# The last feed-forward layer with tokens stationary and weight rows moving

## The diff under test

In the last feed-forward layer the normalised input h is computed (VectorE multiplies by 1/rms, ScalarE adds the shift into an F32R high half, VectorE makes the low half), and its 128x128 tiles become the stationary operand. The input weights are taken in 11 blocks of four 128x1024 tiles; ScalarE and VectorE split each block into F32R halves in four quarters, and three products with 512 moving columns are made per k tile. The sums then have tokens on the partitions. After SiLU and gating, each block's 256 hidden columns are transposed on TensorE (after the third k tile of the next block), copied back, and are stationary for two times two fp32 products of 512 moving columns of the output weights. At the end the 1024 output columns are transposed back in eight products, and residual, final norm and store follow. Loads of the first four input and three output blocks are placed among the ring loads of the earlier tail; the output weights are fetched in runs of 256 columns (1 KB) in place of up to 1024 columns (4 KB).

```diff
--- before.py
+++ after.py
@@ -311,7 +311,7 @@
+            xw, yw = at("x_own", 120, [P, KD, W]), at("s5_y_own", 188.5, [P, KD, W])
             env.update(ring=ring, ring_landed=ring_landed, xw=xw, yw=yw, two=env["two"])
...
@@ -2427,6 +2427,218 @@
+class LastFFN:
+    BLOCKS = F // (2 * P)
+    QUARTERS = 4
+    GROUPS, LAST = 4, 3
+    SUMS = 3
+    LANDED = 32
...
+    def __init__(self, a, env, used, sems, acc, total, xw, hw, gw, xn, sq, rstd, idle):
+        at = env["at"]
+        self.a, self.env, self.acc, self.total = a, env, acc, total
+        self.xw, self.hw, self.gw, self.xn, self.sq, self.rstd, self.idle = xw, hw, gw, xn, sq, rstd, idle
+        self.w_in = at("last_w_in", 124.25, [P, self.GROUPS, 4, KD * P])
+        self.w_out = at("last_w_out", 32, [P, self.LAST, KD, 2 * P])
+        self.wH, self.wL = (at(f"last_w{n}", kib, [P, self.QUARTERS, 2, BANK], F32R) for n, kib in (("H", 56), ("L", 72)))
+        self.hH, self.hL = (at(f"last_h{n}", kib, [P, KD, P], F32R) for n, kib in (("H", 193), ("L", 197)))
+        self.y = at("last_y", 188.5, [P, D])
+        self.gated, self.silu = at("last_gated", 201, [P, 2, 2, P]), at("last_silu", 203, [P, 2, 2, P])
+        landed, stream = env["tile_landed"], env["stream"]
+        self.in_landed, self.out_landed = landed[0:self.GROUPS], landed[self.GROUPS:self.GROUPS + self.LAST]
+        self.hi, self.lo, self.split = stream.hi, stream.lo, stream.tiles
+        self.used, self.before = used
+        act_sem, dve_sem, pe_sem = sems
+        BLOCKS = range(self.BLOCKS)
+        self.A = Steps(act_sem, [f"hi{k}" for k in range(KD)] + [f"silu{b}" for b in BLOCKS] + ["y0", "square0", "square1", "root"], FT)
+        self.V = Steps(dve_sem, ["scaled0"] + [x for k in range(1, KD) for x in (f"scaled{k}", f"lo{k - 1}")] + [f"lo{KD - 1}"]
...
+    def load_in(self, sp, b):
+        for i in range(2):
+            sp.dma_start(self.w_in[:, b % self.GROUPS, 2 * i:2 * i + 2, :],
+                         self.a["w_ffn_in_2"][1, 4 * b + 2 * i:4 * b + 2 * i + 2].rearrange("t p k -> p t k")).then_inc(self.in_landed[b % self.GROUPS], 16)
+            yield
+    def load_out(self, sp, b):
+        sp.dma_start(self.w_out[:, b % self.LAST, :, :],
+                     self.a["w_ffn_out_2"][1][:, :, 2 * b * P:2 * (b + 1) * P].rearrange("m p c -> p m c")).then_inc(self.out_landed[b % self.LAST], 16)
+    def sp_ahead(self, sp):
+        for b in range(self.GROUPS):
+            yield from self.load_in(sp, b)
+            if b < self.LAST:
+                self.load_out(sp, b)
+                yield
+    def sp_rest(self, sp):
+        for b in range(self.LAST, self.BLOCKS):
+            if b + 1 < self.BLOCKS:
+                sp.wait_ge(self.lo, self.split + self.QUARTERS * (b + 2 - self.GROUPS))
+                for _ in self.load_in(sp, b + 1):
+                    pass
+            sp.wait_ge(*self.T.after(f"weighted{b - self.LAST}"))
+            self.load_out(sp, b)
+    def raw(self, n):
+        b, q = n // self.QUARTERS, n % self.QUARTERS
+        return self.w_in[:, b % self.GROUPS, :, 2 * q * P:2 * (q + 1) * P].rearrange("p t (k c) -> p k t c", c=P)
+    def part(self, w, n):
+        return w[:, n % self.QUARTERS, :, :].rearrange("p k (t c) -> p k t c", c=P)
+    def split_hi(self, act, n):
+        b = n // self.QUARTERS
+        if b == self.BLOCKS:
+            return
+        act.wait_ge(self.in_landed[b % self.GROUPS], self.LANDED + 32 * (b // self.GROUPS + 1))
+        if n >= self.QUARTERS:
+            act.wait_ge(self.used, self.before + n - self.QUARTERS + 1)
+        act.activation(self.part(self.wH, n), self.raw(n), ACT.Copy).then_inc(self.hi, 1)
+    def split_lo(self, dve, n):
+        if n // self.QUARTERS == self.BLOCKS:
+            return
+        dve.wait_ge(self.hi, self.split + n + 1)
+        dve.tensor_tensor(self.part(self.wL, n), self.raw(n), self.part(self.wH, n).bitcast(F32), ALU.subtract).then_inc(self.lo, 1)
+    def sums(self, b, q):
+        return self.acc[b % self.SUMS][:, :].rearrange("p (j q c) -> p q j c", j=2, q=2)[:, q]
+    def turned(self, b):
+        return self.acc[5][:, b % 2 * 2 * P:(b % 2 + 1) * 2 * P]
+    def pe(self, pe):
+        acc, hH, hL, wH, wL = self.acc, self.hH, self.hL, self.wH, self.wL
+        y = (acc[3], acc[4])
+        def turn(b):
+            pe.wait_ge(*self.V.after(f"gated{b}"))
+            if b >= 2:
+                pe.wait_ge(*self.V.after(f"copied{b - 2}"))
+            for j in range(2):
+                last = pe.transpose(self.turned(b)[:, j * P:(j + 1) * P], self.gated[:, b % 2, j, :], self.env["ident"][:, :])
+            last.then_inc(self.T.sem, 1)
+        def weigh(b):
+            pe.wait_ge(self.out_landed[b % self.LAST], self.LANDED + 16 * (b // self.LAST + 1))
+            pe.wait_ge(*self.V.after(f"copied{b}"))
+            for half in range(2):
+                for j in range(2):
+                    last = pe.matmul(y[half][:, :].rearrange("p (m c) -> p m c", c=P), self.gw[:, 2 * b + j, 0:P],
+                                     self.w_out[:, b % self.LAST, half * 4:half * 4 + 4, j * P:(j + 1) * P],
+                                     start=(b == 0 and j == 0), stop=(b == self.BLOCKS - 1 and j == 1))
+                if half or b == self.BLOCKS - 1:
+                    last.then_inc(self.T.sem, 1)
+        for b in range(self.BLOCKS):
+            if b >= self.SUMS:
+                pe.wait_ge(*self.V.after(f"gated{b - self.SUMS}"))
+            for k in range(KD):
+                n = self.QUARTERS * b + k // 2
+                if not b:
+                    pe.wait_ge(*self.V.after(f"lo{k}"))
+                if not k % 2:
+                    pe.wait_ge(self.lo, self.split + n + 1)
+                for h, w in ((hH, wH), (hH, wL), (hL, wH)):
+                    last = pe.matmul(acc[b % self.SUMS][:, :], h[:, k, :], w[:, n % self.QUARTERS, k % 2, :],
+                                     start=(k == 0 and h is hH and w is wH), stop=(k == KD - 1 and h is hL))
+                if k % 2:
+                    last.then_inc(self.used, 1)
+                if b and k == 2:
+                    turn(b - 1)
+            if b:
+                weigh(b - 1)
+        turn(self.BLOCKS - 1)
+        weigh(self.BLOCKS - 1)
+        for i, done in enumerate((self.A.after("y0"), self.V.after("y1"))):
+            pe.wait_ge(*done)
+            for m in range(4):
+                last = pe.transpose(acc[i][:, m * P:(m + 1) * P], self.y[:, (4 * i + m) * P:(4 * i + m + 1) * P], self.env["ident"][:, :])
+            last.then_inc(self.T.sem, 1)
+        for m in range(KD):
+            pe.wait_ge(*self.A.after(f"square{m // 4}"))
+            last = pe.matmul(self.total[:, HALO:W], self.env["ones"][:, :], self.sq[:, m, HALO:W], start=(m == 0), stop=(m == KD - 1))
+        last.then_inc(self.T.sem, 1)
+    def act(self, act):
+        s0 = 48 + 3 * KD
+        mods, eps = self.env["mods"], self.env["eps"]
+        for k in range(KD):
+            act.wait_ge(*self.V.after(f"scaled{k}"))
+            act.activation(self.hH[:, k, :], self.hw[:, k, HALO:W], ACT.Identity, bias=mods[:, s0 + k:s0 + k + 1]).then_inc(self.A.sem, 1)
+        for b in range(self.BLOCKS + 1):
+            if b:
+                act.wait_ge(self.used, self.before + self.QUARTERS * b)
+                if b >= 3:
+                    act.wait_ge(*self.V.after(f"gated{b - 3}"))
+                act.activation(self.silu[:, (b - 1) % 2, :, :], self.sums(b - 1, 0), ACT.Silu).then_inc(self.A.sem, 1)
+            if b < self.BLOCKS:
+                for q in range(self.QUARTERS):
+                    self.split_hi(act, self.QUARTERS * (b + 1) + q)
+        act.activation(self.idle[:, :], eps[:, 0:1], ACT.Sqrt)
+        act.wait_ge(*self.T.after("half"))
+        act.activation(self.y[:, 0:BANK], self.acc[3][:, :], ACT.Copy).then_inc(self.A.sem, 1)
+        for i in range(2):
+            act.wait_ge(*self.V.after(f"x{4 * i + 3}"))
+            act.activation(self.sq[:, 4 * i:4 * i + 4, HALO:W], self.xw[:, 4 * i:4 * i + 4, HALO:W], ACT.Square).then_inc(self.A.sem, 1)
+        act.wait_ge(*self.T.after("total"))
+        act.activation(self.rstd[:, HALO:W], self.total[:, HALO:W], ACT.Sqrt, scale=1.0 / D, bias=eps[:, 0:1]).then_inc(self.A.sem, 1)
+    def dve(self, dve):
+        s0, g0 = 48 + 3 * KD, 48 + 5 * KD
+        mods, c_ = self.env["mods"], self.env["c_"]
+        own = slice(HALO, W)
+        for k in range(KD + 1):
+            if k < KD:
+                dve.tensor_tensor(self.hw[:, k, own], self.hw[:, k, own], self.rstd[:, own], ALU.mult).then_inc(self.V.sem, 1)
+            if k:
+                dve.wait_ge(*self.A.after(f"hi{k - 1}"))
+                dve.scalar_tensor_tensor(out=self.hL[:, k - 1, :], in0=self.hw[:, k - 1, own], scalar=mods[:, s0 + k - 1:s0 + k],
+                                         in1=self.hH[:, k - 1, :].bitcast(F32), op0=ALU.add, op1=ALU.subtract).then_inc(self.V.sem, 1)
+        def gated(b):
```

(109 more changed lines are left out.)

## The program it belongs to

```
def rms_norm(x, g):
    x32 = x.astype(jnp.float32)
    y = x32 * lax.rsqrt(jnp.mean(x32 * x32, axis=-1, keepdims=True) + RMS_EPS)
    return (y * g.astype(jnp.float32)).astype(x.dtype)

def swiglu(h, w_in, w_out):
    g, u = jnp.split(h @ w_in, 2, axis=-1)
    return (jax.nn.silu(g) * u) @ w_out

def second_block(x, c, ...):
    c_act = jax.nn.silu(c)
    for i in range(2):                                   # D = 1024, FFN_HIDDEN = 2816, 1024 tokens
        mods = c_act @ w_ada[i] + b_ada[i]
        sh1, sc1, g1, sh2, sc2, g2 = [m[:, None, :] for m in jnp.split(mods, 6, axis=-1)]
        h = modulate(rms_norm(x, norm1_g[i]), sh1, sc1)
        mix = s5_mixer(h, ...) if i == 0 else short_conv_mixer(h, ...)
        x = x + g1 * mix
        h = modulate(rms_norm(x, norm2_g[i]), sh2, sc2)
        x = x + g2 * swiglu(h, w_ffn_in[i], w_ffn_out[i])
    return rms_norm(x, final_g)
```

## Baseline

| | |
|---|---|
| time, 2 runs | 1539.44 us median (1519.74 to 1559.15) |
| the profiled execution's own time | 1406.62 us |
| its span, slowest core | 1404.8 us (cores: 1384.5 to 1404.8) |
| last feed-forward layer, from its first matmul | about 1277 us |
| last matmul of its output sums | about 1396.8 us |
| mean granted TensorE clock, 1100 to 1380 us | 1.00 |
| split of 128x1024 weights in the first block | high half on ScalarE 1056 ns, low half on VectorE 1224 ns |

### One profiled run, no edit

How to read it: one execution, slowest core, us unless ns; L and a number is a source line. 1 busy time by engine, 2 the same in 40 slices (tenths; PEclk the granted TensorE clock), 3 DMA queues, 4 the chain that set the end, 5 groups by cost and what they waited for, 6 DMA issues and landing times. The chain is left out here.

```text
span 1404.8 us, 20376 instructions; the slowest of 8 cores (1384.5 to 1404.8 us)
## 1 busy us (share of the span) xinstructions
PE 1265.7 (90%) x8082; PEld 1072.0 (76%) x8082; DVE 773.7 (55%) x1561; ACT 508.4 (36%) x1007; POOL 81.5 (6%) x155
## 2 busy tenths in 40 slices
PE   5799999899987879999998789995878999999997
PEld 4677775677775657777766568884768999999997
DVE  3777873345686588787886366654781221252210
ACT  5622334555453234555465442228102211102111
POOL 0000000000000202222221100001000000000000
PEclk9999999899998999999999989997989999999999
DMA  7475650223556202322213485546995888888884
GB/s 226 133 219 162 223 184 16 91 75 106 197 181 227 71 30 71 104 65 79 79 50 93 121 293 181 169 145 226 260 356 164 283 291 280 292 294 279 298 282 156
DMA packets 79034, 247.77 MB, mean 176 GB/s; under 512 B 10198, under 2 KB 22358, under 8 KB 76760
## 3 DMA queue, kind: packets, MB, share of 16 engines
q1 hardware_dynamic: 69084, 216.04, 47.9%
q0 software_dynamic: 9856, 30.42, 7.0%
HBM read 222.83 MB, written 27.79 MB: 178 GB/s over the span
## 5 line engine op out<-in xcount | busy, mean ns | idle before, releaser
L233 PE MATMUL half<-hH,wH 128*128 128x512 f32 x576 | 241.4, 419 | 13.8 <-ACTq L589 4.8
L233 PE MATMUL half<-hH,wL 128*128 128x512 f32 x576 | 230.6, 400 | 0.0
L233 PE MATMUL half<-hL,wH 128*128 128x512 f32 x576 | 230.3, 400 | 0.0
L2590 PE MATMUL tail_acc<-tail_h,tail_ring 128*128 128x131 f32 (+1 forms) x1792 | 202.0, 274 | 0.0
L2590 PEld LDWEIGHTS tail_acc<-tail_h,tail_ring 128*128 128x128 f32 x1792 | 201.5, 190 | 0.0
L233 PEld LDWEIGHTS half<-hH,wH 128*128 128x128 f32 x576 | 111.9, 194 | 42.0 <-issue 19.0
L233 PEld LDWEIGHTS half<-hH,wL 128*128 128x128 f32 x576 | 111.4, 193 | 25.2
L233 PEld LDWEIGHTS half<-hL,wH 128*128 128x128 f32 x576 | 111.9, 194 | 22.4 <-issue 1.2
L2552 DVE TENSOR_TENSOR tail_scaled<-tail_acc,tail_rstd 128x131 f32<-128x131 f32 (+3 forms) x112 | 32.9, 294 | 126.1 <-PE tail_acc L2590 125.4
L2590 PE MATMUL tail_acc<-tail_g,tail_ring 128*128 128x128 f32 (+1 forms) x832 | 96.4, 275 | 0.0
L2590 PEld LDWEIGHTS tail_acc<-tail_g,tail_ring 128*128 128x128 f32 x832 | 94.7, 191 | 0.0
(11 more groups left out here) (389 smaller groups left out, 2161.7 us busy)
## 6 DMA issues: line engine op xcount, KB each, us to landing
tail_ring<-in_w_ffn_in SPq DMA_DIRECT2D x88, 512.0 KB, 4.8
y_mlstm<-in_w_ada SPq DMA_DIRECT2D x42, 512.0 KB, 6.3
w_stage<-in_w_in SPq DMA_DIRECT2D x36, 512.0 KB, 4.2
tail_ring<-in_w_ffn_out SPq DMA_DIRECT2D x32, 512.0 KB, 5.2
y_mem<-in_w_ada SPq DMA_DIRECT2D x30, 512.0 KB, 5.3
out_w_ada<-in_w_ada SPq DMA_DIRECT2D x24, 512.0 KB, 4.9
tail_ring<-in_conv_w_in SPq DMA_DIRECT2D x24, 512.0 KB, 5.1
tail_ring<-in_ssm_w_out SPq DMA_DIRECT2D x16, 512.0 KB, 11.3
```

Source lines behind the costliest of these rows:

```text
L233: last = pe.matmul(bank(n, c0, c1), w[:, b, k * P:(k + 1) * P], s["rhs"](x, k)[:, c0:c1], start=(k == 0 and w is self.wH and x == 0), stop ...
L2590: last = pe.matmul(acc[t % NACC][:, s["c0"]:c1], ring[:, n % RING, j * P:(j + 1) * P], s["rhs"][:, k, s["c0"]:c1], start=(k == 0), stop=(k ...
```

## Forecast, written ahead of the run

TensorE was taken to bound the kernel where the change acts; 14 us less steady work against longer serial ends gave a net gain near 6 us, stalls cost 3: 1539 - 6 + 3, about 1536 us, range 1505 to 1564.

## Timing with the edit

Slower: a run takes 1.7% more time than it did.

The changed kernel takes 1440.74 us in the median of 11 runs (1427.22 to 1505.51), the kernel before 1410.47 us in the median of 10 runs. The ratio is 1.0166, with a 95% interval of 1.0119 to 1.0213: about 23 us slower. Some executions of either kernel are disturbed (the cores of a die show a lower granted clock and the time is longer): the two runs of before that the prediction started from were such, so its 1539 us was too high a base, and the ratio compares the undisturbed ones alone, which is why it isn't the quotient of the two medians.

A forecast was written before the change was run, and what follows sets the result against it.

The forecast's parts named there:

- the price of the prefetch: Earlier tail: 11 MB of loads within 107 us need about 390 GB/s; 0 to 16 us of stalls, 3 likely.
- The base: Whole kernel before the change: 1539 us, from two runs that differ by 39 us, to which the terms were added.
- The new layer's products: Last layer: TensorE's steady part falls by 14 us to 104 us, with F32R products 61, fp32 output products 38, transposes 5.
- Splits hidden: Last layer: splitting costs VectorE 4 x 1.22 and ScalarE 4 x 1.06 us per block, hidden below TensorE's 9.4 us.
- Serial ends: Last layer: about 4.5 us idle ahead of the first product; at the end 9 us in place of 5.
- The clock: Granted clock falls after gaps, 10 us more; named only in the strongest way to slower.
- the way in which it might be slower: Prefetch stalls the ring and 1 KB runs stall the blocks, 25 us together, plus 10 us of lower clock: 1569 us.

## Review

### Why the prediction was wrong

It said no change, 3 us faster than its base on balance, and the kernel became 1.7% slower. The main cause of the measured outcome is the prefetch of 11 MB during the earlier tail (all of the work on the core's own tokens ahead of the last layer): it filled the DMA engines (share 1.00 at 323 to 330 GB/s on all eight cores from 1130 to 1180 us, for 0.86 at 283 before), ring loads landed after 13.2 us instead of 4.8, and TensorE waited for them and had a lower clock for part of the time. The earlier tail grew from 209.9 us to 233 us on two cores and to 243 to 247 us on six. With the same loads cut to a sixteenth it took 213 to 216 us; with the loads added to the kernel before, which has nothing of the new layer, that kernel became slower by the ratio 1.0228.

- **The step that failed: the price of the prefetch.** It was put at 0 to 16 us, 3 us likely. On core 6, the earlier tail grew by 23 us: 12.2 us of waits for ring loads, 2.9 us behind the splits of the last layer's first weight block, 5.1 us by 10.2 us at a clock of 0.50, and some 2 us that no row accounts for. Of its three short stretches at 0.50 one began as a wait for a ring load ended, one after the wait behind the splits, and one ahead of all these waits, so that not all of the 5.1 us is the prefetch's. With the loads added to the kernel before, the cores at full clock lost 15 to 17 us, 10.6 to 13.2 us of them in waits. On six cores of the changed kernel the waits were shorter, 3.1 to 10.8 us, but the lower clock took 23 to 31 us, most of it at 0.81; the prediction's sum had no term for the clock.
- **Why it was priced so low.** The prediction took 389 GB/s, a stretch of 10 us on core 6 in the kernel before, as a rate to be had for 107 us on eight cores. Over 90 us the engines moved 322 GB/s on core 1, with a share of 1.00, and asked were about 390 (4 MB in 10.7 us). The kernel before had told as much: 283 GB/s at a share of 0.86 gives 329 at 1.00. It also shows what was special in the short stretch: core 6 moved 412 GB/s from 1045 to 1050 us while core 7 moved 3 (on each core's own timeline), and only 327 and 318 GB/s from 1030 to 1040 us, when the engines of both were full. Cores 0 and 1 (416 and 3) and cores 5 and 4 (418 and 0) show the same from 1045 to 1050 us. In the tail all cores load at once. No run changed what a neighbour loads, so this reading is not tested further.
- **The base.** The prediction added its terms to 1539 us, the median of two runs. Ten runs gave 1410.47 us, and the profiled execution, 1406.62 us, had already said so. For this reason, and not for the price of the prefetch, the forecast of 1536 us lies 95 us above the measured 1440.74 us. That the ratio of 1.0166 is within 2%, as the prediction held likely, is luck: it expected a small gain and a small cost, and a gain of 7 us met a cost of 23 to 37 us.
- **The new layer's products: right in size.** Forecast were 104 us for TensorE's steady part, as F32R products at 0.23 us, fp32 products and transposes; measured 105 to 106 us from first to last product on cores at full clock, for 119.6 us before. One term was off by 5 us: an fp32 product of 512 columns takes 0.76 us and not 0.86, which made room for slower first products after each start.
- **Splits hidden: right for the steady blocks, missed for the first.** Later blocks never made TensorE wait. But the first block's four low halves, 4.6 us of VectorE, stand ahead of the residuals of the convolution's output, and TensorE waited 2.9 us there. The prediction had no such term.
- **Serial ends: right in size.** Forecast 4.5 us ahead of the first product and 4 us more at the end; measured 4.2 us and 2.5 us (drain 10.4 us for 7.9).
- **The clock: left to the way in which it might be slower.** That sentence named 25 us of stalls, those of the new layer's blocks among them, and 10 us of clock. The blocks never stalled. The sum of 35 us is near the 33 to 37 us by which the earlier tail grew on six cores, but by luck: there the waits for ring loads were 3.1 to 10.8 us and the clock took 23 to 31 us. These six cores had 0.81 for 149 to 160 us in the profiled execution, begun in pairs of cores at the same time, on core 1 at 1194 us, between a wait that ended at 1189 us and one that ended at 1202 us. No core of the kernel before had one in its profiled execution.

The page "TensorE: Matmul & The Clock Gate" of the Trainium skill, in the part "Seeing it yourself", describes a peak-current limit that takes the whole die to 13/16 of the clock and holds it while the load lasts. The level agrees with the 0.81 seen here. The extent doesn't: cores 2 and 3 fell 42 us before 0 and 1 of the same die, and cores 6 and 7 didn't at all, though 4 and 5 did; it ended about 160 us after it began with the products running on, and the kernel before ran 330 us of products on eight cores at 1.00. The measurement decides here.

The page "DMA: Bandwidth & Descriptors" of the Trainium skill, in "Where 436 GB/s comes from", puts a core's share of HBM at about 358 GB/s. The 323 to 330 GB/s at a full DMA share, with all cores loading, lie under such a bound, and the 390 that were asked above it; the 412 GB/s of core 6, while core 7 moved 3, went beyond it, so such a bound doesn't hold for a core at each moment.

What stays open: whether a gap of TensorE, or the prefetch at all, triggers the long stretch at 0.81 or merely meets a moment when it would come anyway. It speaks for the prefetch that the profiled execution of the changed kernel had it on six cores in the tail and nowhere else, and that of the kernel before not at all. But it also came in the first block of the profiled executions of all four experiments, at places that they didn't touch; two cores of eight had it after gaps made without loads; and with the loads spread over more ring loads no core had it in the tail, though TensorE waited 5.0 to 8.5 us there. Timed runs of the kernel before have such cores, too: in one of 1422.94 us the mean clock was 0.938 and 0.944 on cores 0 and 1 and 0.962 to 0.968 on the others. That more bytes in flight make it likelier was not separated from the waits that they cause.

### What to carry to other kernels

Before a prefetch is laid over work that is fed by loads, add its rate to what is running and compare the sum with the full-share rate (the stretch's GB/s divided by its DMA share), over the whole length of the prefetch, not with a short peak, which may be one in which a neighbour loads nothing. Here 283 GB/s at 0.86 gave 329, and 323 to 330 came out. Where the sum is above that, the ring's slack is spent first and then the working engine pays, and a TensorE that waits 2 us may lose another 1.6 us at a lower clock. When the loss is in a stage that the change seems not to touch, compare the stages one by one on every core: here the layer that was rewritten had become 7 us faster.

### What the runs showed of the hardware that was not expected

- A third level of the granted clock, 0.81, held for 149 to 160 us and began and ended in pairs of cores (4 and 5 at 1128 us, 2 and 3 at 1152, 0 and 1 at 1194 in the changed kernel). In each of the six pairs that had it in the tail, in three kernels, it was over 159 to 162 us after it began; fp32 records of 131 columns then follow each other at 0.133 us instead of 0.112.
- A gap of 1.97 us in TensorE's work was followed by a clock of 0.50 for some us in 23 of 40 cases on eight cores and by none in the others, at the same places of the same program.
- Cores at 0.81 wait less for loads (3.1 to 4.6 us against 10.6 to 13.2 us in the kernel before with the prefetch added): they use up 151 records' worth of weights in 20 us, not 181. The waits alone understate the loss.
- A core's DMA engines at a share of 1.00 moved 412 to 418 GB/s on three cores while the neighbour moved 0 to 3 GB/s, and 315 to 351 GB/s while both loaded (kernel before, 1045 to 1050 us and 1030 to 1040 us).
- An fp32 product with 512 moving columns takes 0.76 us, 3.4 times one with 128 (0.224 us).
